# A hybrid decoder block on eight cores: loads of rotary weights and tables placed differently in the first norm

## What was changed

Before, GpSimd asked for the four weight tiles of the rotated columns when x tiles 2 and 3 had landed (the first behind tile 2, the other three behind tile 3), and SyncE asked for the whole of both tables between x tiles 4 and 5. Now the four weight tiles are asked for one by one behind x tiles 2, 3, 5 and 6. The tables are asked for in four parts of 512 tokens (256 KB for each table), ahead of x tiles 5, 7, 9 and 11, each part with a semaphore of its own, on which VectorE waits before it turns the queries of these 512 tokens.

```diff
@@ -206,6 +206,7 @@
     k.x_in = [one(f"x_in{i}", 16) for i in range(4)]
+    k.turn_in = [one(f"turn_in{i}", 16) for i in range(4)]
@@ -1073,8 +1074,8 @@
-    if i == 0:
-        dve.wait_ge(*k.const_in.at("xrot"))
+    if w == "q":
+        dve.wait_ge(*k.turn_in[j].at("all"))
@@ -1489,9 +1490,8 @@
 def pool_program(pool, k):
     pool_big(pool, k, ("mv", 0))
-    for i, key in enumerate(COLS[:4]):
-        if i < 2:
-            pool.wait_ge(*k.x_in[2 + i].at(2 + i))
+    for t, key in zip((2, 3, 5, 6), COLS[:4]):
+        pool.wait_ge(*k.x_in[t % 4].at(t))
         pool_col(pool, k, key)
@@ -1570,6 +1570,11 @@
+    def load_turn(j):
+        cs = slice(j * 512, (j + 1) * 512)
+        sp.dma_start(out=T["p_cos"][:, cs], in_=d["c_xcos"][:, cs]).then_inc(*k.turn_in[j].mark("all"))
+        sp.dma_start(out=T["p_sin"][:, cs], in_=d["c_xsin"][:, cs]).then_inc(*k.turn_in[j].mark("all"))
+
@@ -1579,8 +1584,9 @@
     load_x(3)
     load_x(4)
-    sp_const(sp, k, (("p_cos", d["c_xcos"]), ("p_sin", d["c_xsin"])), "xrot")
     for t in range(5, NT):
+        if t % 2 == 1 and t < 13:
+            load_turn(t // 2 - 2)
         load_x(t)
```

## The program it belongs to

```python
D_MODEL = 2048; BATCH = 8; SEQ = 2048
MOBA_HEADS = 8; MOBA_HEAD_DIM = 128; ROT_DIM = 32; ROPE_THETA = 500000.0

def reference(x, attn_norm_w, w_in, ret_norm_w, w_ret_up, w_moba_up, w_out,
              ffn_norm_w, w_ffn_up, conv_w, conv_b, w_ffn_down, final_norm_w):
    ...
    h = rmsnorm(x, attn_norm_w[l])
    proj = h @ w_in[l]
    rq, rk, rv, rg, mq, mk, mv, g_ret, g_moba = jnp.split(proj, split_at, axis=-1)
    ...
    o_ret = retention(rq, rk, rv)
    ...
    mq = rotary(mq.reshape(B, S, MOBA_HEADS, MOBA_HEAD_DIM), ROT_DIM, ROPE_THETA)
    mk = rotary(mk.reshape(B, S, MOBA_HEADS, MOBA_HEAD_DIM), ROT_DIM, ROPE_THETA)
    o_moba = moba_attention(mq, mk, mv)
    merged = jax.nn.sigmoid(g_ret) * (o_ret @ w_ret_up[l]) + jax.nn.sigmoid(g_moba) * (o_moba @ w_moba_up[l])
    x = x + merged @ w_out[l]
    h2 = rmsnorm(x, ffn_norm_w[l])
    up = causal_dwconv(h2 @ w_ffn_up[l], conv_w[l], conv_b[l])
    a, b = jnp.split(up, 2, axis=-1)
    x = x + (jax.nn.silu(a) * b) @ w_ffn_down[l]
    return rmsnorm(x, final_norm_w)
```

## Baseline

| quantity | value |
| --- | --- |
| time, median of 3 runs | 3960.1 us (3882.24, 3960.1, 4530.31) |
| the profiled execution's own time | 3862.52 us |
| its span, slowest core (core 1) | 3861.5 us |
| spans of the 8 cores | 3844.4 to 3861.5 us |
| mean granted TensorE clock of the cores | 0.988 to 0.991 |
| TensorE busy | 3722.6 us (96%) |
| TensorE busy, 40 to 60 us and 60 to 80 us | 14.52 and 10.21 us of 20 |
| DMA share, 40 to 60 us and 60 to 80 us | 1.01 and 0.91 |
| share of TensorE in the chain that ended last | 89% |

### Its profile

One profiled execution on the slowest core, in us unless ns is written; L12 is line 12 of the kernel. 1 busy time (PEld: TensorE's weight loads), 2 busy tenths in 40 slices (PEclk: granted clock), 3 DMA queues, 4 the chain that ended last, 5 costly groups with the idle time before them and its releaser, 6 DMA issues.

```text
span 3861.5 us, 54184 instructions; the slowest of 8 cores (3844.4 to 3861.5 us)
## 1 busy us (share of the span) xinstructions
PE 3722.6 (96%) x18672; PEld 1750.3 (45%) x18672; DVE 1593.7 (41%) x3519; ACT 1186.1 (31%) x2207; POOL 176.7 (5%) x334
## 2 busy tenths in 40 slices
PE   5999889999998999998999999999999999999999
PEld 2445444444443444444444444444444444444444
DVE  2456756455451111112335555555555553111222
ACT  4345554222341111110324444444444442000111
POOL 0100000000000000000000000000000000010000
PEclk9999989999999999999999999999999999999999
DMA  8378766233064343334752232323432334868542
GB/s 221 78 114 133 122 133 117 47 62 61 19 124 73 65 87 62 64 67 131 227 164 61 59 66 59 66 59 66 107 66 59 66 63 72 237 184 185 175 150 95
DMA packets 419177, 392.61 MB, mean 102 GB/s; under 512 B 345056, under 2 KB 365152, under 8 KB 403680
## 3 DMA queue, kind: packets, MB, share of 16 engines
q1 hardware_dynamic: 371904, 250.71, 24.3%
q0 software_dynamic: 47008, 138.43, 20.8%
HBM read 379.11 MB, written 98.04 MB: 124 GB/s over the span
## 4 chain that ended last, share of the span: by engine, by line
PE 89%; DMA 4%; DVE 2%; SPq 2%; issue 2%; ACT 1%; DVEq 0%; POOL 0%; ACTq 0%; POOLq 0%
PE ps L355 58%; PE ps L789 16%; PE ps L366 6%; PE ps L708 5%; DMA m_pt<-m_p 1%; DVE m_s L1169 1%; PE ps L518 1%; PE ps L485 1%; DMA p_xt<-x 1%; DMA wv<-w_big 1%; DMA scr_mfill<-m_k 1%; SPq L1645 0%; PE ps L692 0%; DMA m_k<-scr_mrot 0%; SPq L1730 0%
## 5 line engine op out<-in xcount | busy, mean ns | idle before, releaser
L355 PE MATMUL ps<-h2T,fring 128*128 128x512 bf16 x5632 | 1215.9, 379 | 0.0
L355 PEld LDWEIGHTS ps<-h2T,fring 128*128 128x128 bf16 x5632 | 551.0, 98 | 664.3
L355 PE MATMUL ps<-hT,wt 128*128 128x512 bf16 x3712 | 840.0, 380 | 3.6 <-DVE r_rt L1066 2.6
L789 PE MATMUL ps<-d_wd,d_gtt 128*128 128x512 bf16 x2816 | 608.1, 379 | 0.0
L355 PEld LDWEIGHTS ps<-hT,wt 128*128 128x128 bf16 x3712 | 360.5, 98 | 417.0 <-issue 9.5
L789 PEld LDWEIGHTS ps<-d_wd,d_gtt 128*128 128x128 bf16 x2816 | 275.5, 98 | 332.4 <-issue 0.4
L1372 DVE SCALAR_TENSOR_TENSOR f_yb<-f_ub,f_convw,f_yb 128x512 f32<-128x512 f32 x352 | 264.5, 752 | 341.4 <-ACT f_yb L1006 322.7
L1372 DVE SCALAR_TENSOR_TENSOR f_ya<-f_ua,f_convw,f_ya 128x512 f32<-128x512 f32 x352 | 264.5, 752 | 237.9 <-ACT f_ya L1006 219.6
L366 PE MATMUL ps<-wv,hT 128*128 128x512 bf16 x1536 | 359.1, 385 | 0.0
L1324 DVE TENSOR_TENSOR g_sg<-ps,g_sg 128x512 f32<-128x512 f32 x128 | 82.5, 686 | 495.9 <-PE ps L355 494.6
L1401 DVE TENSOR_TENSOR e_xr<-ps,e_xr 128x512 f32<-128x512 f32 x128 | 87.8, 690 | 438.2 <-PE ps L789 390.8
(11 more groups left out here) (128 smaller groups left out, 2566.0 us busy)
## 6 DMA issues: line engine op xcount, KB each, us to landing
fring<-w_upt POOLq DMA_DIRECT2D x88, 512.0 KB, 7.0
wt<-w_cols POOLq DMA_DIRECT2D x71, 512.0 KB, 7.4
e_xr<-scr_x SPq DMA_DIRECT2D x32, 1024.0 KB, 6.9
scr_gt<-f_g SPq DMA_DIRECT2D x44, 512.0 KB, 3.8
d_gtt<-scr_gt SPq DMA_DIRECT2D x32, 704.0 KB, 9.9
p_xt<-x SPq DMA_DIRECT2D x16, 1024.0 KB, 6.9
o_xb<-x SPq DMA_DIRECT2D x16, 1024.0 KB, 6.5
scr_x<-o_xb SPq DMA_DIRECT2D x16, 1024.0 KB, 5.7
```

The costliest lines, as they stand in the source:

```text
L355: mm = pe.matmul(k.ps[bank][:, :], wt[:, w0 + kc, :], acts[:, kc, j * 512:(j + 1) * 512], start=(kc == 0), stop=(kc == last))
L789: mm = pe.matmul(k.ps[n % 8][:, :], gt[:, kc * 128:(kc + 1) * 128], T[f"d_wd{w}"][:, kc, :], start=(kc == 0), stop=(kc == NH - 1))
```

## A guess before measuring

The prediction took x tile 5's load to bound the first norm, and TensorE alone from there. With 11 us of idling and 1.9 us of slow restart gone, 13 us in sum, 3872 became 3859 us, range 3838 to 3935.

## On the chip

Change in run time: -0.36%.

| | before | after |
| --- | --- | --- |
| median of all executions | 3865.78 us (15) | 3854.1 us (15) |
| ratio, 95% interval | | 0.9964 (0.9949 to 0.998) |
| profiled execution | 3862.52 us | 3849.97 us |
| its slowest core's span | 3861.5 us (core 1) | 3848.9 us (core 6) |
| mean of its eight cores' spans | 3855.1 us | 3840.2 us |

The kernel became 0.36% faster, 14 us of 3864 (the interval runs from 8 to 20 us).

What follows compares the result with a forecast made beforehand.

Steps and rivals of the forecast that it cites:

- Tile 5's wait is what bounds the first norm: First norm: the path runs through x tile 5's load, landing 29.98 us after request; from there the chain is TensorE alone.
- of 30 us some 19 stay: Load of x tile 5: of some 7 MB sharing the 30 us, 4.5 MB stay, so it takes an estimated 19 us.
- About 11 of the 12 us of idling go: TensorE ahead of tile 5: first transpose at 59 us, TensorE free at 57.8 us, so about 11 us of idling go.
- The slow restart: TensorE behind the idling: transposes at 1.87 us (usual 0.89), value matmuls at 4.54 (usual 3.62); together 1.9 us go.
- The moved loads are there in time: After tile 5: tables for tokens 512 on and weights 3 and 4, wanted 8 us per tile later, should be there.
- The way to end slower: Tile 6 no earlier, fourth weight tile takes twice its 14.5 us, TensorE idles again: 14.5 us lost against 13, about 3874.
- The sum, 13 us: Whole kernel: 11 us of idling plus 1.9 us of slow restart make 13 us, 0.3%; everything behind moves forward unchanged.
- The time, 3859 us: Whole kernel: 3872 us, the middle of 3862.5 profiled and 3882.2 lowest timed, less the gain, comes to 3859 us.

## Afterwards

### Why the prediction was nearly right, and where it missed

The main cause of the gain is that TensorE waits less for x tile 5. From 40 to 70 us the DMA engines are full (share 1.0), and before the change 2 MB of tables and four weight tiles were moved ahead of or beside tile 5. None of the tables (VectorE first read them at 69.3 us on the slowest core after the change) and only two of the weight tiles were wanted so early. The mean idle time ahead of tile 5 fell from 11.2 to 1.6 us, and the first attention scores, which follow the first norm, came 10.6 us earlier. With the tables moved alone the span was 6.7 us shorter, with the weight tiles moved alone 6.7 us, with both 13.4 us (standard error about 1 us each).

- *Tile 5's wait is what bounds the first norm, and everything behind it is TensorE's chain.* Right as far as the first norm goes. Tile 5 began 9.3 us earlier in the mean of the cores, and the first attention scores came 10.6 us earlier.
- *What counts is the bytes that share the DMA engines; of 30 us some 19 stay.* Right in kind, good in size: on the slowest core the load took 20.8 us. The tables moved alone brought tile 5 4.6 us forward and the weight tiles moved alone 6.1 us, which shows that the transfers of both queues count. The prediction spoke of both as one queue; the tables are asked for by SyncE and the weight tiles by GpSimd. The Trainium skill, "DMA: Bandwidth & Descriptors", section "Issuing engines are not separate DMA queues", says that transfers started by different engines end up on the same 16 DMA engines and interleave; by these two runs, the trace agrees. What gained here was asking for the loads later; no run moved a load from one queue to another.
- *About 11 of the 12 us of idling go.* A little too much: 8.9 us between the slowest cores (11.96 us on core 1 before, 3.05 us on core 6 after), 9.6 us in the mean.
- *The slow restart (the first matmuls behind the idling, at the lower clock) goes as well, 1.9 us.* This is the step that failed. The restart stayed slow on three of eight cores, among them the slowest, where the transposes took 1.86 us again. In the mean it fell from 2.0 to 0.8 us, 1.2 us won and not 1.9. What was left of the wait was enough: the granted clock was 0.65 between 59 and 61 us and 0.50 between 61 and 63 us, the lower of its two levels (1.2 GHz), on a core that had idled for 3.05 us. The prediction took the restart as gone as soon as most of the idling was. With the first quarter of both tables asked for behind tile 5 too, no core idled there, and the restart was gone from all eight. The 1.9 us were also a little high for their own core: the prediction set 1.87 us of transposes against 0.89 us, which is their share of the chain, where TensorE's timeline has 1.06 us. From tile 5 to tile 6 that core took 9.5 us and not 7.8, a price of 1.7 us.
- *The moved loads are there in time.* Right: after tile 5 TensorE waits for nothing on any core until the end of the transposes, though on the slowest core the DMA engines stay full until 80 us.
- *The way to end slower, a second wait at tile 6.* It didn't come with the change, but it is real. With both tables left whole and asked for behind tile 5, TensorE idled for 3.4 us at tile 6 in the mean and restarted slowly on five of eight cores, and the kernel won 7.9 us and not 13.4.
- *The sum, 13 us.* The measured gain is 14 us, with an interval from 8 to 20. The first norm accounts for 10.6 us of it, 2.4 us less than the prediction had put there, so that the sum came out so near is partly luck. What brought the rest isn't settled: the profiles hold one execution of each kernel, and in the other kernels run here the gain of the whole was between 0.8 us less and 2.4 us more than that of the first scores.
- *The time, 3859 us.* The median is 3854.1 us. The difference lies mostly in the time of the kernel before, taken as 3872 us, halfway between two readings; over 15 executions its median is 3865.78 us, 6 us lower. The range, 3838 to 3935 us, was seven times as wide as the gain, so the time alone would have told little; the mechanism is borne out by the two halves of the change.

### What to carry to other kernels

At the start of a kernel, while the DMA engines are full, order the loads by when they are wanted, over all queues together, since a load on another queue holds up the urgent one as well. Count the issuing too: here two table transfers ahead of an urgent tile cost it about 2.5 us before it was even asked for. Large tables are worth cutting when the whole of them would hold up the next urgent tile; a tile that they already stand behind landed no sooner for it here. Expect the full price of a wait to include the slow restart of TensorE, and count that part as surely won only when the wait itself is gone: with the wait cut from 11.2 to 1.6 us in the mean, it went on five of eight cores and stayed on three.

### What the runs showed of the hardware

- Waits of about the same length ended differently. After the change one core idled for 2.98 us ahead of tile 5 and lost nothing behind it (1.05 us for the transposes, 7.8 us from tile 5 to tile 6), while two others idled for 3.05 and 3.24 us and took 1.86 and 1.87 us for the transposes. Yet a core that had idled for only 2.20 us still needed 9.5 us from tile 5 to tile 6, and with part of the tables behind tile 5 one core took 5.30 us for the value matmuls of tile 4, where 3.62 is usual, behind 2.94 us of idling. With both tables whole behind tile 5, a core idled for 3.17 us ahead of tile 6 and lost nothing. So the length of the wait alone doesn't settle it.
- The Trainium skill, "TensorE: Matmul & The Clock Gate", section "Seeing it yourself", tells of a limiter that takes a die to 13/16 of its clock once three of its cores run dense matmuls. The trace of the profiled execution after the change doesn't bear this out: TensorE was busy on all eight cores, and the mean granted clock of each was 0.989 to 0.992. There the measurement decides.
- SyncE's issue of a table transfer behind several others took time of its own: in the kernel before, issuing `p_sin` held it for 0.67 to 2.00 us, depending on the core, and tile 5 was asked for only behind it.
- A median landing time says little of the transfer that counts: that of the x tiles rose from 6.9 to 12.2 us, while tile 5's fell from 30.0 to 20.8 us, and the kernel was the faster for it.
